# An HGRN gate stage in two parts, with the i-copies and the gMLP work set between them

**Trace summary.** How to read it: one execution, slowest core, us unless ns; L and a number is a source line. 1 busy time by engine, 2 the same in 40 slices (tenths; PEclk the granted TensorE clock), 3 DMA queues, 4 the chain that set the end, 5 groups by cost and what they waited for, 6 DMA issues and landing times.

```text
span 2274.4 us, 21273 instructions; the slowest of 8 cores (2248.0 to 2274.4 us)
## 1 busy us (share of the span) xinstructions
PE 1427.1 (63%) x7582; PEld 714.7 (31%) x7582; DVE 939.6 (41%) x1227; ACT 971.1 (43%) x1547; POOL 653.1 (29%) x521
## 2 busy tenths in 40 slices
PE   3406586767676585867676386858586467767534
PEld 0002242424242342424242233324242224343212
DVE  1222352535344443535253544445353444434343
ACT  1233244545454345444454435454544345353324
POOL 0001132242424233323323233233332142333321
PEclk8557678888888797888888687978788588888765
DMA  6790201020203210110103220201012220200022
GB/s 180 225 316 22 74 19 56 1 74 1 74 5 102 74 64 11 38 37 19 56 5 102 74 74 1 74 1 65 10 37 73 72 75 1 74 1 37 5 88 67
DMA packets 44309, 135.62 MB, mean 60 GB/s; under 512 B 6502, under 2 KB 11494, under 8 KB 44192
## 3 DMA queue, kind: packets, MB, share of 16 engines
q1 hardware_dynamic: 44204, 134.26, 18.0%
HBM read 98.85 MB, written 35.40 MB: 59 GB/s over the span
## 4 chain that ended last, share of the span: by engine, by line
PE 51%; DVE 16%; ACT 14%; DMA 9%; POOL 5%; issue 4%; SPq 0%; DVEq 0%; POOLq 0%; ACTq 0%
PE bank L193 48%; DVE E L560 5%; PE bank L198 4%; DMA STG<-w_out 3%; POOL Sp L601 3%; ACT XN L558 2%; DVE RS L634 2%; DVE STMP L599 2%; ACT E L563 2%; DMA X<-w_in 2%; DVE ATT L585 2%; DMA X<-w_ada 2%; ACT RS L628 1%; DVE KT L578 1%; DVE MIX L635 1%
## 5 line engine op out<-in xcount | busy, mean ns | idle before, releaser
L193 PE MATMUL bank<-HT,Win 128*128 128x512 bf16 (+1 forms) x2720 | 583.0, 374 | 6.8 <-ACT X L507 6.8
L193 PE MATMUL bank<-Win,HT 128*128 128x512 bf16 (+1 forms) x1040 | 267.9, 423 | 311.8 <-ACT VH L503 311.8
L193 PEld LDWEIGHTS bank<-HT,Win 128*128 128x128 bf16 x2720 | 257.7, 100 | 306.1 <-issue 31.4
L193 PE MATMUL bank<-WOG,MIX 128*128 128x512 bf16 (+1 forms) x1040 | 265.5, 416 | 20.3 <-DVE MIX L635 20.3
L193 PEld LDWEIGHTS bank<-Win,HT 128*128 128x128 bf16 (+1 forms) x1040 | 109.7, 107 | 466.0 <-ACT VH L503 319.8
L198 PE MATMUL bank<-IDF,XN 128*128 128x128 f32 (+1 forms) x520 | 111.1, 384 | 225.3 <-DVE XN L454 225.2
L560 DVE TENSOR_TENSOR_SCAN E<-BM,XN 128x512 f32<-128x512 f32 (+1 forms) x68 | 120.8, 1776 | 293.7 <-ACT XN L558 293.7
L601 POOL TENSOR_TENSOR Sp<-STMP,DEC 128x512 f32<-128x512 f32 x128 | 139.6, 1090 | 269.9 <-DVE STMP L599 242.5
L663 POOL TENSOR_TENSOR X<-X,SHF 128x1024 f32<-128x1024 f32 (+1 forms) x65 | 197.7, 3070 | 24.0 <-DVE X L661 24.0
L526 DVE TENSOR_TENSOR SG<-bank,SG 128x512 f32<-128x512 f32 (+1 forms) x68 | 45.2, 664 | 355.1 <-PE bank L193 354.4
L536 POOL TENSOR_TENSOR MIX<-SG,SPb 128x512 bf16<-128x512 f32 (+1 forms) x68 | 86.0, 1265 | 333.9 <-DVE SPb L532 333.9
(11 more groups left out here) (124 smaller groups left out, 1864.8 us busy)
## 6 DMA issues: line engine op xcount, KB each, us to landing
X<-xp SPq DMA_DIRECT2D x64, 512.0 KB, 6.9
yp<-X SPq DMA_DIRECT2D x64, 512.0 KB, 3.0
STG<-w_out SPq DMA_DIRECT2D x40, 512.0 KB, 4.4
X<-w_in SPq DMA_DIRECT2D x18, 448.0 KB, 6.3
X<-w_ada SPq DMA_DIRECT2D x14, 512.0 KB, 7.1
STG<-w_in SPq DMA_DIRECT2D x14, 448.0 KB, 6.1
STG<-w_ada SPq DMA_DIRECT2D x10, 512.0 KB, 6.9
X<-w_adaf SPq DMA_DIRECT2D x10, 512.0 KB, 8.0
```

The source lines that it names most:

```text
L193: op(PE, lambda: nc.tensor.matmul(out, lhsT, rhs, start=start, stop=True, skip_group_check=True, **kw), reads=reads, writes=[bb], inc=last)
```

**Timings so far.**

| what | value |
|---|---|
| time, median of 2 runs | 2321.13 us (2260.92 to 2381.35) |
| profiled execution, time | 2275.99 us |
| its span, slowest of 8 cores | 2274.4 us |
| cores, shortest to longest span | 2248.0 to 2274.4 us |
| busy: TensorE (PE) | 1427.1 us, 63% |
| busy: VectorE (DVE) | 939.6 us, 41% |
| busy: ScalarE (ACT) | 971.1 us, 43% |
| busy: GpSimd (POOL) | 653.1 us, 29% |
| chain that ended last | PE 51%, DVE 16%, ACT 14%, DMA 9%, POOL 5%, issue 4% |

**Task.**

```python
h = rmsnorm(x, norm_g) * (1.0 + scale) + shift
z = h @ w_in                     # u | v | ga (gMLP, 512 columns each), q | f | i | g (HGRN, 512 each)
v = layernorm(v, ln_v_g, ln_v_b)
sp = einsum('gij,bnjgc->bnigc', Wm, v) + b_sp
a_out = u * sp * silu(ga)

q = silu(qb)
fg = lb + (1 - lb) * sigmoid(fb)
k, log_f, vf = 1 - fg, log(fg), ib
b = cumsum(log_f) within a block
q_dec, k_inv, decay = q * exp(b), k * exp(-b), exp(b_last)
att = where(causal, q_dec @ k_inv.T, 0)
o = att @ vf + q_dec @ S_start   # S carried from block to block
b_out = rmsnorm(o, gnorm_g) * silu(gb)
x = x + gate * (concat(a_out, b_out) @ w_out)
y = final_norm(x)
```

**Modification.**

`g_mm` is divided into `g_ib` (i projection and its copy to IB) and `g_gmlp`. `g_hA` is divided into `g_hA1` (projections, Tanh and Silu), `g_hA2a` (the four Ln) and `g_hA2b` (k, scans, Exps, products). The Ln results go to a float32 view of MIX (Q2) in place of TH. The order of a group is now v1, hA1, v2, hA2a, ib, hA2b, gmlp.

```diff
@@ -513,11 +513,14 @@
                     dma(vso[16:32, :], VHF[32:48, :], reads=[bVHF], dbuf=bVHF)
                 pinned.discard(bk[2])
 
-        def g_mm(c):
-            T, TS, NT, sample = c.T, c.TS, c.NT, c.sample
+        def g_ib(c):
+            T, TS, NT = c.T, c.TS, c.NT
             for t in range(NT):
                 bk = tm_chunk(c, t, OI)
                 op(ACT, lambda: nc.scalar.activation(IB[:TS, t, :], bk[0][:TS, 0:512], AF.Copy), reads=[bk[1]], writes=[bIB[t]])
+
+        def g_gmlp(c):
+            T, TS, NT = c.T, c.TS, c.NT
             for cg in range(4):
                 j = cg % 2
                 bga = fm_chunk(c, OGA + cg * 128)
@@ -537,13 +540,12 @@
                    reads=[bSG[j], bSPb], writes=[bMIX[cg]])
 
         KKs = [SG[:, 0, :], SG[:, 1, :]]; bKKs = bSG
+        MIXf = MIX[:].rearrange("p k t -> p (k t)").bitcast(F32)
+        Q2 = [MIXf[:, h * 512:(h + 1) * 512] for h in range(4)]; bQ2 = [[bMIX[2 * h], bMIX[2 * h + 1]] for h in range(4)]
         EIs = [SPb[:, :], STMP[:].rearrange("p h v -> p (h v)")]; bEIs = [bSPb, bSTMP]
 
-        def g_hA(c):
-            T, bstep = c.T, c.bstep
-            nblk = len(c.blocks)
-            bm0 = 512 if c.sample else 0
-            d0 = c.blocks[0][0] + c.blocks[0][1] - 1
+        def g_hA1(c):
+            T = c.T
             for h in range(4):
                 bf_ = fm_chunk(c, OF + h * 128)
                 op(ACT, lambda: nc.scalar.activation(TH[h][:, 0:T], bf_[0][:, 0:T], AF.Tanh, scale=0.5), reads=[bf_[1]], writes=[bTH[h]])
@@ -551,14 +553,24 @@
                 op(ACT, lambda: nc.scalar.activation(Q[h][:, 0:T], bq_[0][:, 0:T], AF.Silu), reads=[bq_[1]], writes=[bQ[h]])
                 bg_ = fm_chunk(c, OGB + h * 128)
                 op(ACT, lambda: nc.scalar.activation(SGB[:, h, 0:T], bg_[0][:, 0:T], AF.Silu), reads=[bg_[1]], writes=[bSGB[h]])
+
+        def g_hA2a(c):
+            T = c.T
+            for h in range(4):
+                op(ACT, lambda: nc.scalar.activation(Q2[h][:, 0:T], TH[h][:, 0:T], AF.Ln, bias=C0[:, h:h + 1], scale=C1[:, h:h + 1]),
+                   reads=[bTH[h], bC], writes=bQ2[h])
+
+        def g_hA2b(c):
+            T, bstep = c.T, c.bstep
+            nblk = len(c.blocks)
+            bm0 = 512 if c.sample else 0
+            d0 = c.blocks[0][0] + c.blocks[0][1] - 1
             for h in range(4):
                 j = h % 2
                 op(DVE, lambda: nc.vector.tensor_scalar(KKs[j][:, 0:T], TH[h][:, 0:T], NC1[:, h:h + 1], C1[:, h:h + 1], ALU.mult, ALU.add),
                    reads=[bTH[h], bC], writes=[bKKs[j]])
-                op(ACT, lambda: nc.scalar.activation(TH[h][:, 0:T], TH[h][:, 0:T], AF.Ln, bias=C0[:, h:h + 1], scale=C1[:, h:h + 1]),
-                   reads=[bTH[h], bC], writes=[bTH[h]])
-                op(DVE, lambda: nc.vector.tensor_tensor_scan(E[:, j, 0:T], BM[:, bm0:bm0 + T], TH[h][:, 0:T], 0.0, ALU.mult, ALU.add),
-                   reads=[bTH[h], bCONST], writes=[bE[j]])
+                op(DVE, lambda: nc.vector.tensor_tensor_scan(E[:, j, 0:T], BM[:, bm0:bm0 + T], Q2[h][:, 0:T], 0.0, ALU.mult, ALU.add),
+                   reads=bQ2[h] + [bCONST], writes=[bE[j]])
                 op(ACT, lambda: nc.scalar.activation(EIs[j][:, 0:T], E[:, j, 0:T], AF.Exp, scale=-1.0), reads=[bE[j]], writes=[bEIs[j]])
                 op(ACT, lambda: nc.scalar.activation(E[:, j, 0:T], E[:, j, 0:T], AF.Exp), reads=[bE[j]], writes=[bE[j]])
                 op(ACT, lambda: nc.scalar.activation(DEC[:, 0:nblk, h], E[:, j, d0:T:bstep], AF.Copy), reads=[bE[j]], writes=[bDEC])
@@ -695,9 +707,12 @@
             if g + 1 < NG_:
                 load_x(g + 1)
             g_v1(cur)
-            g_hA(cur)
+            g_hA1(cur)
             g_v2(cur)
-            g_mm(cur)
+            g_hA2a(cur)
+            g_ib(cur)
+            g_hA2b(cur)
+            g_gmlp(cur)
             if g % 4 == 0:
                 seq_setup(b)
             g_hB(cur)
@@ -737,7 +752,7 @@
         yrows = [[(ys[0:16, :], 0, 16), (ys[16:32, :], 32, 48)]]
         sc = mkctx([(xa, xb)], 64, 64, 1, [(0, 32, 4), (32, 64, 5)], [(0, 16, "s0"), (32, 16, "s1")], 32, WMTS, CGS, MKS[:, :],
                    yrows, gate_tile=(gt, gtb), sample=True)
-        g_in(sc); g_v1(sc); g_hA(sc); g_v2(sc); g_mm(sc); g_hB(sc); g_hC(sc); g_hD(sc); g_out(sc)
+        g_in(sc); g_v1(sc); g_hA1(sc); g_v2(sc); g_hA2a(sc); g_ib(sc); g_hA2b(sc); g_gmlp(sc); g_hB(sc); g_hC(sc); g_hD(sc); g_out(sc)
         for i, key in enumerate(("s0", "s1")):
             dma(sso[i].rearrange("h d v -> d h v"), S[key], reads=[bS[key]], dbuf=bS[key])
```

**After the run.** Faster: a run takes 9.8% less time than it did.

The kernel with the change takes 2036.71 us (median of 11 runs), the kernel before in the paired runs 2260.22 us (median of 10). The ratio is 0.9016, with a 95% interval of 0.9006 to 0.9026: 9.8% faster, some 223 us. The profiled execution of after took 2044.39 us, with a span of 2042.8 us on its slowest core. The two medians are of all executions; the ratios, and the times of the last experiment, leave out those in which one die ran at a visibly lower clock.

What follows compares the result with a forecast made beforehand. TensorE's 311.8 us wait for VH behind ScalarE's gate chain was taken as the bound. Group terms summed to 30.0 us against 44.4: 230 us over 16, plus a little in the sample stage, 2276 to about 2040; 1990 to 2125, 8 in 10.

Steps and rivals of the forecast that it cites:

- The sum: Last gate activation to last SPb: 44.4 us before, 30.0 after, gaining 14.4 us a group, 230 us over 16.
- last gate activation, four VH: Start of the interval on ScalarE: last gate activation 0.6 us, then four VH 3.1 us.
- table load and four Ln: On ScalarE after VH: the table load and four Ln take 4.5 us.
- four i-copies: Four IB copies after the Ln: 2.4 us, with TensorE's i-projection of some 7.2 us beneath these terms.
- Exp part, to the next table load: After the IB copies: Exp, KI, QD at 1.27 us each, two scans at 2.06, closing Exps, small gaps: 9.5 us.
- table load and first Silu: After the Exp part, ahead of the gMLP rounds: table load and first Silu take 1.9 us.
- four gMLP rounds: End of the interval: four rounds of SPb 0.74 us and MIX 1.27 us, 8.0 us together.
- TensorE's stop for the first Silu: With banks for six of eight gate and u projections during the Exps, TensorE stops only some 2 us.
- The feared case: gMLP Silu behind Exps: TensorE out of banks, serial rounds add some 15 us a group, near 2280 us; no separate chance.

Runs made afterwards that it cites:

- the last experiment: Against the kernel after, the i-copies moved behind the scans and Exps, with VH early and the four Ln in a row kept: 2040.9 us, ratio about 0.904.

**Why the prediction was right.**

**The main cause of the result is that TensorE no longer waits for the PSUM banks of the v projection.** In the kernel before it stood 311.8 us for them, 19.5 us in each of 16 groups, because the copy that empties them (VH) lay on ScalarE behind the whole gate chain, which is Ln, scan and Exps, head after head. With VH put ahead of that chain and nothing else changed, the kernel took 2101.5 us, against 2261.3 before: 160 of the 223 us. That it was the bank, and not the values of VH or the length of the chain, was shown with ScalarE's order left alone: the i projection was given the four other banks, the wait fell by 110 us and the time by 109 us.

**The second part is a shorter gate chain.** With the four Ln in a row and VH left late, the kernel took 2204.4 us, 57 us less. With both parts, and the i-copies (they carry the i projection out of its banks) left behind the Exps, it took 2040.9 us, against some 2258 us for the kernel before: 217 us, the sum of the two. Where the i-copies stand is worth next to nothing once both are done: 2040.9 us with them late, 2036.7 with them early, measured at separate times and with only two executions of the former. Without the Ln in a row, early i-copies cost 49 us, since the first Ln then waits for TensorE's i projection.

**The sum.** The prediction counted the time from a group's last gate activation to the end of its last SPb, the gMLP's last step on VectorE: 44.4 us before, 30.0 us after. Measured over the groups it went from 44.45 to 30.26 us (medians). The terms, in one group:

| term | forecast, us | measured, us |
|---|---|---|
| last gate activation, four VH | 3.7 | 3.3 |
| table load and four Ln | 4.5 | 4.1 |
| four i-copies | 2.4 | 1.9 |
| Exp part, to the next table load | 9.5 | 11.0 |
| table load and first Silu | 1.9 | 1.9 |
| four gMLP rounds | 8.0 | 8.1 |

The one term that was clearly mis-sized is the Exp part. The prediction listed an Exp, the products KI and QD on GpSimd, two scans at 2.06 us and the closing Exps. In the trace the way leads from KI through VectorE's k, scan, k and scan to the closing Exps: the two k, 1.40 and 1.43 us, stood in no term, QD lies beside them, and the scans took 2.29 us. A k had taken 0.52 us before, with GpSimd idle; now a GpSimd product runs at the same time. The small terms came out shorter and made up for it, which is luck. TensorE's stop for the first Silu was forecast at some 2 us and was 3.05 us.

**The whole.** The forecast began at 2276 us, the one execution that had been profiled, and took off 236 us. The kernel before has a median of 2260 us in the paired runs, and the change took off 223. Two misses nearly cancel, so that the time came within 4 us of the forecast is partly luck. The starting point was 16 us too high, and the gain some 13 us too large. No single term makes up the 13 us. In the profiled executions, as means of the eight cores, the 16 intervals together went from 711.9 to 484.7 us, 227 us against 230 forecast; what lies behind the last of them, with the sample stage, became 3 us shorter, against some 6. What the prediction left out is the stretch of output and input projections between groups: its 15 occurrences became 13 us longer (609.4 to 622.9 us), and all the rest 11 us shorter. In one of them the granted clock was still 0.50 for the first 4 us of the bulk of the output projection, where in one of the kernel before it was 1.00 from there on. The remaining 4 us are the difference between the profiled executions and the medians.

**The other side.** The feared case was that the gMLP, now behind the Exps on ScalarE and sharing tiles with them, would run in serial rounds that add some 15 us a group, and so give all of the gain back. The rounds do run one after another, each waiting for the shared SPb, but the four take 8.1 us, as the sum had priced them, and TensorE had done six of the eight gate and u chunks during the Exps.

**What to carry to other kernels.**

A TensorE gap whose releaser is a cheap evacuation points at the order of the engine that evacuates: look at what stands ahead of it there, and move the bank-freeing copy in front of work that frees nothing. Before reordering, count how many chunks TensorE has banks for during the chain that is left, and price that chain with every instruction on its way, at what each takes when its engines work together. Moving a second copy early can hurt when it waits for TensorE and stands in front of the chain: here it cost 49 us, and it cost nothing only where other work of ScalarE, the four Ln, filled that wait.

**What the runs showed of the hardware.**

**VectorE and GpSimd take longer beside each other.** A VectorE k (tensor_scalar, 128x512 float32 in SBUF) took 0.52 us in a group of the kernel before, with GpSimd idle, and 1.40 us beside a GpSimd product in one of the kernel after; a scan took 1.22 us with GpSimd idle, and 2.29 us with it at work. GpSimd's QD went from 1.27 to 2.19 us. In these groups it is the one that begins second that takes longer: a QD that began during a scan took 2.19 us, and a scan that began during a QD, in the kernel before, 2.06 to 2.13 us; a QD that began ahead of a scan or a k took 1.26 or 1.27 us even so. Groups of VectorE in the same stretch of a group (busy us, mean ns | idle), first of the kernel before:

```profile
L560 DVE TENSOR_TENSOR_SCAN E<-BM,XN 128x512 f32<-128x512 f32 x4 | 7.5, 1870 | 16.9 <-ACT XN L558 16.9
...
L556 DVE TENSOR_SCALAR SG<-XN,NC,C 128x512 f32<-128x512 f32 x3 | 1.6, 519 | 0.0
```

then of the kernel after:

```profile
L572 DVE TENSOR_TENSOR_SCAN E<-BM,MIX 128x512 f32<-128x512 f32 x4 | 7.0, 1754 | 14.0 <-ACT MIX L560 14.0
L570 DVE TENSOR_SCALAR SG<-XN,NC,C 128x512 f32<-128x512 f32 x3 | 3.4, 1119 | 3.3 <-POOL KI L577 3.3
```

The Trainium skill, Perfetto Trace Analysis, section Optimizing Scalar/DVE Operations, says that GpSimd and VectorE share an SBUF read port, and that a VectorE instruction that uses two ports holds it alone. These rows fit that; which ports an instruction used isn't shown, and no run changed this overlap by itself.

**The same matmuls can meet either level of TensorE's clock.** After a wait of 1.36 us, at a granted clock of 1.00, the i projection ran 32 matmuls in 7.08 us; after the 19.5 us wait in the kernel before the same 32 took 9.13 us, with the clock at 0.50 (the lower level, 1.2 GHz) for the first 3.8 us. And with the same matmuls and gaps of about 1 us ahead of it, the bulk of the output projection began at a granted clock of 1.00 in one kernel and 0.50 in another, and the stretch that it opens took 40.20 and 41.96 us (medians of the slowest cores). Within one kernel it varies too: 3 of 15 such stretches of the kernel after took 40.20 us, the others 41.60 or more. Why the clock stood higher in one than in the other is not shown.
